# Modulation products in full fp32 from unsplit weights, in four column groups of TensorE

### Which function is being tuned?

```python
mp = _modulation(c_ctx[None], w_mod[layer], b_mod[layer])   # SiLU(cond) @ w_mod + b_mod, six parts
ms = _modulation(c, w_mod[layer], b_mod[layer])
hp = _modulate(xp, mp[0], mp[1])                            # x * (1 + scale) + shift
hs = _modulate(xs, ms[0], ms[1])
# layer 0: y = latent attention and retention; layer 1: y = short convolution
xp = _layer_norm(ALPHA * xp + mp[2] * yp, ln_g[layer, 0], ln_b[layer, 0])
hp = _modulate(xp, mp[3], mp[4])
# layer 0: f = dense SwiGLU; layer 1: f = top-2 of 8 SwiGLU experts
xp = _layer_norm(ALPHA * xp + mp[5] * fp, ln_g[layer, 1], ln_b[layer, 1])
```

### What was edited?

A modulation unit is no longer split. TensorE multiplies the raw fp32 weights with the raw fp32 conditions. The stationary operand is 32 columns (16 of each condition) in place of 128, and K block k of a unit writes to partitions 32k to 32k+31 of bank 6, so that the four blocks of a unit use four column groups; a chunk's second unit accumulates on its first. The selection matrices add four rows per condition in place of two. `raw` buffers of modulation units are freed by TensorE (semaphore `mod_used`, twice a unit), and the split buffers and their semaphores count the other units only. All waits on `w_used` are renumbered for that (left out below).

```diff
@@ -139,6 +139,24 @@
 assert FFN_UNITS % RAW == 0 and FFN_UNITS % SPLIT == 0
+IS_MOD = [name == "mod" for name, _, _ in STREAM]
+def split_no(n):
+    return n - sum(IS_MOD[:n])
+def mod_no(n):
+    return sum(IS_MOD[:n])
+def is_mod(n):
+    return n < U_MOE and IS_MOD[n]
 def dense_unit(u):
     return AT["ffn", u]
...
@@ -160,8 +178,8 @@
     parts["ident"] = np.eye(P, dtype=np.float32)
     parts["iota"] = np.broadcast_to(col, (P, P)).astype(np.float32)
     sel = np.zeros((P, 2, P), np.float32)
-    sel[[0, 32], 0] = 1.0
-    sel[[64, 96], 1] = 1.0
+    sel[[0, 32, 64, 96], 0] = 1.0
+    sel[[16, 48, 80, 112], 1] = 1.0
     parts["selrow"] = sel.reshape(P, -1)
     parts["selcol"] = np.ascontiguousarray(sel[:, :, 0])
     parts["decay_at"] = np.stack([i + 1, P - 1 - i, i, P - i], 1)
...
@@ -302,13 +320,11 @@
         R_GATE = region(8 * KB)
         gate_bc = place("gate_bc", [P, 2, D], F32, R_GATE)
         R_COND_T = region(4 * KB)
-        st_cond = place("st_cond", [P, KD, P], F32R, R_COND_T)
+        st_cond = place("st_cond", [P, KD, 32], F32, R_COND_T)
         mod_col = own("mod_col", [P, 8, KD, 2])
         cols0 = own("cols0", [P, 96])
         cols1 = own("cols1", [P, 112])
         cond_f = own("cond_f", [P, 16])
-        cond_hi = own("cond_hi", [P, 16], F32R)
-        cond_lo = own("cond_lo", [P, 16], F32R)
         small = own("small", [P, 64])
         lg = own("lg", [P, 16])
         dec = own("dec", [P, 4, HEADS])
...
@@ -422,17 +438,23 @@
             return k if e is None else e * per + k
 
         def act_split(act, n, e=None):
-            s = n % SPLIT
-            if n >= SPLIT:
-                act.wait_ge(sem("w_used"), val(n - SPLIT + 1, FFN_UNITS, e))
+            if is_mod(n):
+                return
+            no = split_no(n)
+            s = no % SPLIT
+            if no >= SPLIT:
+                act.wait_ge(sem("w_used"), val(no - SPLIT + 1, FFN_UNITS, e))
             for part, cols in enumerate(unit_parts(n)):
                 act.wait_ge(sem(f"raw_landed{n % RAW}_{part}"), val(16 * (n // RAW + 1), 16 * FFN_UNITS // RAW, e))
                 nc.scalar.copy(w_hi[:, s, cols], raw[:, n % RAW, cols]).then_inc(sem("w_hi_ready"), 1)
 
         def dve_split(dve, n, e=None):
-            s = n % SPLIT
+            if is_mod(n):
+                return
+            no = split_no(n)
+            s = no % SPLIT
             for part, cols in enumerate(unit_parts(n)):
-                dve.wait_ge(sem("w_hi_ready"), val(2 * n + part + 1, 2 * FFN_UNITS, e))
+                dve.wait_ge(sem("w_hi_ready"), val(2 * no + part + 1, 2 * FFN_UNITS, e))
                 nc.vector.tensor_tensor(w_lo[:, s, cols], raw[:, n % RAW, cols], w_hi[:, s, cols].bitcast(F32),
                                         ALU.subtract).then_inc(sem("w_ready"), 1)
 
...
@@ -506,8 +528,9 @@
         class Weights:
 
             def __init__(self, pe, n, e=None):
-                pe.wait_ge(sem("w_ready"), val(2 * n + 2, 2 * FFN_UNITS, e))
-                self.hi, self.lo = w_hi[:, n % SPLIT, :], w_lo[:, n % SPLIT, :]
+                no = split_no(n)
+                pe.wait_ge(sem("w_ready"), val(2 * no + 2, 2 * FFN_UNITS, e))
+                self.hi, self.lo = w_hi[:, no % SPLIT, :], w_lo[:, no % SPLIT, :]
 
             def used(self, ins):
                 ins.then_inc(sem("w_used"), 1)
...
@@ -541,7 +564,10 @@
                 for (nk, src), (part, cols) in zip(weight_unit(t, n, e), enumerate(unit_parts(n))):
                     if n >= RAW:
                         parts = part + 1 if cols.stop <= unit_parts(n - RAW)[part].stop else 2
-                        sp.wait_ge(sem("w_ready"), val(2 * (n - RAW) + parts, 2 * FFN_UNITS, e))
+                        if is_mod(n - RAW):
+                            sp.wait_ge(sem("mod_used"), 2 * mod_no(n - RAW) + parts)
+                        else:
+                            sp.wait_ge(sem("w_ready"), val(2 * split_no(n - RAW) + parts, 2 * FFN_UNITS, e))
                     dst = raw[:, n % RAW, cols].rearrange("p (k n) -> p k n", k=nk)
                     sp.dma_start(dst, src).then_inc(sem(f"raw_landed{n % RAW}_{part}"), 16)
 
...
@@ -691,12 +717,14 @@
                     if MOD_ORDER[place_ - 1] in GATES:
                         pe.wait_ge(sem("post_done"), MOD_POSTS[place_])
                 for half in halves:
-                    w = Weights(pe, AT["mod", g] + half)
+                    n = AT["mod", g] + half
                     for k in range(4):
-                        kc, cols = 4 * half + k, slice(k * 512, (k + 1) * 512)
-                        mm(ps[:, 6, :], st_cond[:, kc, :], w.hi[:, cols], start=kc == 0, stop=False)
-                        last = mm(ps[:, 6, :], st_cond[:, kc, :], w.lo[:, cols], start=False, stop=kc == KD - 1)
-                    w.used(last)
+                        if k % 2 == 0:
+                            pe.wait_ge(sem(f"raw_landed{n % RAW}_{k // 2}"), 16 * (n // RAW + 1))
+                        last = mm(ps[32 * k:32 * k + 32, 6, :], st_cond[:, 4 * half + k, :],
+                                  raw[:, n % RAW, k * 512:(k + 1) * 512], start=half == 0, stop=half == 1)
+                        if k % 2:
+                            last.then_inc(sem("mod_used"), 1)
 
             def mod_post(g, conds=(0, 1)):
 
...
@@ -759,7 +787,7 @@
             pe.wait_ge(sem("rows_in"), 16 * 6)
             nc.tensor.transpose(ps[:, 1, 0:91], vec_rows[0:91, 0, :], ident[0:91, 0:91])
             nc.tensor.transpose(ps[:, 1, 96:208], vec_rows[0:112, 1, :], ident[0:112, 0:112]).then_inc(sem("cols_ready"), 1)
-            pe.wait_ge(sem("cond_ready"), 4)
+            pe.wait_ge(sem("cond_ready"), 2)
             modulations(MOD_FIRST, flush=True)
             pe.wait_ge(sem("x_in"), 32)
             pe.wait_ge(sem("cols_done"), 2)
...
@@ -1393,7 +1421,7 @@
                 act.wait_ge(sem("act_step"), step[0])
 
             def mod_copy(g):
-                act.wait_ge(sem("w_used"), AT["mod", g] + 2)
+                act.wait_ge(sem("mod_used"), 4 * MOD_ORDER.index(g) + 4)
                 dst = gate_parts(g)[0] if g in GATES else mod_sums(g)
                 nc.scalar.copy(dst, ps[:, 6, :]).then_inc(sem("m4_ready"), 1)
 
...
@@ -1428,8 +1456,7 @@
                         nc.scalar.copy(hT[0][:, 4 * half:4 * half + 4, cols], out).then_inc(sem("hT_hi"), 1)
 
             act.wait_ge(sem("cond_turned"), 1)
-            chain(nc.scalar.activation(cond_f[:, :], ps[:, 0, 0:16], ACT.Silu))
-            nc.scalar.copy(cond_hi[:, :], cond_f[:, :]).then_inc(sem("cond_hi"), 1)
+            nc.scalar.activation(cond_f[:, :], ps[:, 0, 0:16], ACT.Silu).then_inc(sem("cond_in_sbuf"), 1)
             act.wait_ge(sem("cols_ready"), 1)
             nc.scalar.copy(cols1[:, :], ps[:, 1, 96:208]).then_inc(sem("cols_done"), 1)
             nc.scalar.copy(cols0[:, 0:91], ps[:, 1, 0:91]).then_inc(sem("cols_done"), 1)
...
@@ -1891,15 +1918,14 @@
                     if i < TILES - 1:
                         dve.wait_ge(sem("acc_out"), (TILES - 1) * k + i + 1)
                     else:
-                        dve.wait_ge(sem("w_used"), last_unit + 1)
+                        dve.wait_ge(sem("w_used"), split_no(last_unit) + 1)
                 return wait
 
 
-            dve.wait_ge(sem("cond_hi"), 1)
-            chain(tt(cond_lo[:, :], cond_f[:, :], cond_hi[:, :].bitcast(F32), ALU.subtract))
-            for g, (src, o) in enumerate(((cond_hi, 0), (cond_lo, 0), (cond_hi, 8), (cond_lo, 8))):
-                nc.vector.tensor_copy(st_cond[:, :, 32 * g:32 * g + 32],
-                                      src[:, o:o + 8].bitcast(F32).unsqueeze(2).broadcast_to([P, KD, 32])).then_inc(sem("cond_ready"), 1)
+            dve.wait_ge(sem("cond_in_sbuf"), 1)
+            for cond in (0, 1):
+                nc.vector.tensor_copy(st_cond[:, :, 16 * cond:16 * cond + 16],
+                                      cond_f[:, 8 * cond:8 * cond + 8].unsqueeze(2).broadcast_to([P, KD, 16])).then_inc(sem("cond_ready"), 1)
             split(0)
             dve.wait_ge(sem("cols_done"), 2)
             modulations(MOD_FIRST, flush=True)
...
```

More of the change, by code:

```diff
@@ L591, in get @@
                 pool.dma_start(dst, src).then_inc(sem(name), 16)
-            pool.wait_ge(sem("w_used"), 3)
+            pool.wait_ge(sem("mod_used"), 6)
             get(X[:, 0, :], t["x_prompt"][0], "x_in")
             get(X[:, 1:3, :], t["x_sample"][0].rearrange("(t p) d -> p t d", p=P), "x_in")
-            pool.wait_ge(sem("w_used"), 2 * len(MOD_FIRST))
+            pool.wait_ge(sem("mod_used"), 4 * len(MOD_FIRST))
             get(lg[:, 0:8], t["ret_decay_fwd"].broadcast_to([P, 8]), "dec_in")
@@ L649, in _ @@
                                                 ).then_inc(sem("rows_landed"), 16)
-                    pool.wait_ge(sem("w_used"), U_MOE + (N_EXP - 1) * FFN_UNITS + 1)
+                    pool.wait_ge(sem("w_used"), split_no(U_MOE) + (N_EXP - 1) * FFN_UNITS + 1)
                 else:
@@ L1446, in _ @@
```

(22 more changed lines are left out.)

### What does the profiler show before the change?

The page is one execution under the profiler, slowest core; times in us unless marked ns, Lnnn a source line. Parts: engine busy times, 40 slices in busy tenths (PEclk is TensorE's granted clock), DMA queues, the critical chain, the costliest instruction groups (busy, mean ns, idle before and its releaser), DMA issues.

```text
span 1832.8 us, 20709 instructions
## 1 busy us (share of the span) xinstructions
PE 1682.1 (92%) x7867; PEld 1388.7 (76%) x7867; DVE 1245.2 (68%) x1516; ACT 996.8 (54%) x1325; POOL 83.3 (5%) x98
## 2 busy tenths in 40 slices
PE   6889989899999978999799998999999989999991
PEld 5867767688778758997687777878887878888780
DVE  5565356745453357766655457989998988899895
ACT  5753354343333343444444435877777767787770
POOL 1003300110000000000000000000000000000002
PEclk9989999999999989999899999999999999999996
DMA  9543144396354335655255557999999999999993
GB/s 333 185 136 123 62 140 160 100 322 241 127 189 129 102 105 170 205 185 184 96 178 175 175 195 276 368 367 377 370 380 352 370 340 355 373 370 378 369 351 116
DMA packets 205244, 436.59 MB, mean 238 GB/s; under 512 B 13391, under 2 KB 46778, under 8 KB 205114
## 3 DMA queue, kind: packets, MB, share of 16 engines
q1 hardware_dynamic: 195050, 398.20, 61.9%
q0 software_dynamic: 8368, 30.42, 4.9%
q10 hardware_dynamic: 1696, 6.29, 0.9%
HBM read 426.59 MB, written 20.86 MB: 244 GB/s over the span
## 4 chain that ended last, share of the span: by engine, by line
PE 70%; DVE 11%; DMA 9%; ACT 6%; issue 4%; POOL 1%; SPq 0%; ACTq 0%; DVEq 0%; POOLq 0%
PE ps L517 21%; PE ps L519 20%; PE ps L518 20%; DVE w_lo L436 6%; DMA raw<-in_exp_gate 3%; ACT w_hi L430 3%; DMA raw<-in_exp_up 2%; DMA raw<-in_exp_down 2%; PE ps L697 2%; PE ps L698 1%; PE ps L1159 1%; ACT hf L1422 1%; DMA g_rows<-h_rows,row_at 1%; DVE prod_exp L2163 1%; PE ps L926 1%
## 5 line engine op out<-in xcount | busy, mean ns | idle before, releaser
L436 DVE TENSOR_TENSOR w_lo<-raw,w_hi 128x1024 fp32r<-128x1024 f32 (+1 forms) x760 | 895.1, 1216 | 243.9 <-ACT w_hi L430 236.5
L430 ACT CAST w_hi<-raw 128x1024 fp32r<-128x1024 f32 (+1 forms) x760 | 769.0, 1047 | 393.8 <-PE ps L519 261.2
L517 PE MATMUL ps<-w_hi,gT_hi 128*128 128x512 f32 x792 | 317.7, 401 | 18.8 <-issue 8.1
L519 PE MATMUL ps<-w_hi,gT_lo 128*128 128x512 f32 x792 | 311.3, 393 | 0.0
L518 PE MATMUL ps<-w_lo,gT_hi 128*128 128x512 f32 x792 | 311.0, 393 | 0.0
L517 PE MATMUL ps<-w_hi,prodT_hi 128*128 128x512 f32 x528 | 211.8, 401 | 8.8 <-DVE prod_dense L2163 5.2
L519 PE MATMUL ps<-w_hi,prodT_lo 128*128 128x512 f32 x528 | 207.4, 393 | 0.0
L518 PE MATMUL ps<-w_lo,prodT_hi 128*128 128x512 f32 x528 | 207.0, 392 | 0.0
L517 PEld LDWEIGHTS ps<-w_hi,gT_hi 128*128 128x128 f32 x792 | 150.3, 190 | 52.8 <-issue 11.4
L519 PEld LDWEIGHTS ps<-w_hi,gT_lo 128*128 128x128 f32 x792 | 150.2, 190 | 32.5
L518 PEld LDWEIGHTS ps<-w_lo,gT_hi 128*128 128x128 f32 x792 | 150.6, 190 | 29.6
(11 more groups left out here) (355 smaller groups left out, 1840.8 us busy)
## 6 DMA issues: line engine op xcount, KB each, us to landing
raw<-in_exp_gate SPq DMA_DIRECT2D x176, 512.0 KB, 5.7
raw<-in_exp_up SPq DMA_DIRECT2D x176, 512.0 KB, 5.7
raw<-in_exp_down SPq DMA_DIRECT2D x176, 512.0 KB, 5.3
raw<-in_w_mod SPq DMA_DIRECT2D x96, 512.0 KB, 4.8
y_rows<-in_exp_up POOLq DMA_DIRECT2D x8, 1536.0 KB, 28.3
raw<-in_w_in_conv SPq DMA_DIRECT2D x24, 512.0 KB, 6.0
raw<-in_ffn_gate SPq DMA_DIRECT2D x22, 512.0 KB, 5.0
raw<-in_ffn_up SPq DMA_DIRECT2D x22, 512.0 KB, 5.9
```

The lines of the kernel that those rows point to most:

```text
L430: nc.scalar.copy(w_hi[:, s, cols], raw[:, n % RAW, cols]).then_inc(sem("w_hi_ready"), 1)
L436: nc.vector.tensor_tensor(w_lo[:, s, cols], raw[:, n % RAW, cols], w_hi[:, s, cols].bitcast(F32), ALU.subtract).then_inc(sem("w_ready"), 1)
L517: nc.tensor.matmul(out, a[0], b[0], start=start, stop=False)
L519: return nc.tensor.matmul(out, a[1], b[0], start=False, stop=stop)
```

### What were the times without the change?

| | |
|---|---|
| time, median of 3 (lowest, highest) | 1839.3 us (1837.12, 1841.72) |
| profiled execution: span | 1832.8 us |
| TensorE busy | 1682.1 us, 92% |
| VectorE busy | 1245.2 us, 68% |
| ScalarE busy | 996.8 us, 54% |
| all splits, ScalarE (`w_hi`, L430), 760 pieces | 769.0 us |
| all splits, VectorE (`w_lo`, L436), 760 pieces | 895.1 us |
| loads of `w_mod`, 96 of 512 KB, issue to landing | 4.8 us |

### What was predicted before the run?

The prediction took mostly TensorE to bound the kernel where the change acts. From 1839.3 us, +4 for products and -24 for splits gave about 1819 us; it predicted 1818 us, range 1780 to 1872.

### What happened to the run time?

The edit cost 0.52% of the run time.

The changed kernel took 1849.2 us (median of 20 runs, 1844.1 to 1854.6), the kernel before 1839.5 us in the same sessions. The ratio is 1.0052, with a 95% interval of 1.0038 to 1.0066: slower by about 10 us, where 1818 us had been forecast. The profiled executions took 1846.7 and 1832.8 us.

The account below looks back on a forecast made before the run.

Parts of the forecast that it names:

- +4 us for the products: Chain up to 840 us: the modulation products' 54 us become about 58, as full fp32 products replace split ones.
- -24 us for splits no longer waited for: Chain up to 840 us: of 57 us held by splits, 20 to 25 us go; the sum takes 24.
- one product of full fp32 costs 0.87 us in series: Modulation products on TensorE: 512 columns, two instructions, about 0.43 us a step; four in series cost 3.5 us a unit.
- column groups overlap only by halves, 2.0 us a unit: Modulation units on TensorE: second half of one product overlaps first half of the next, 4 to 5 steps; held likeliest.
- time for full overlap, 1788 us: Modulation units: if the four column-group products overlap fully, about 1.0 us a unit and a kernel of about 1788 us.
- 20 to 25 us of the split waits would go from the chain: Of 57 us of splits on the chain to 840 us, this part goes; the rest belongs to units still split.
- a modulation split stands in the queue ahead: Convolution: it delays the splits the next unit waits for, 1.06 + 2.37 us in one such place.
- held buffers may cost a few us of load time: Modulation units hold their raw buffer until their products are done, which may cost a few us of load time.
- the step of 0.23 us: Modulation units before the change: the chain advances 0.23 us per split product at full clock, about 1.85 us a unit.
- The strongest way to the other side: Column groups do not overlap, the chain's 54 us grow to about 100, the early stage starves at low clock: about 1870 us.
- the chance of 0.25 for a slower kernel: Whole kernel: slower 0.25, against 0.68 for faster by over 0.3% and 0.07 for within 0.3%.

### Why was the prediction wrong?

The main cause of the 10 us is this. Modulation units, no longer split, hold their load buffers until TensorE has multiplied them, and the products, now half as long, no longer fill the time that TensorE spends waiting for splits; in the longer waits its clock falls to the lower level. By the traces that took back the 12 us gained at the front and 13.5 us more by the time the experts began. Four measurements carry it, beside the 1849.2 us of the changed kernel. With only ScalarE and VectorE no longer splitting ahead at the last modulation chunk of retention it took 1838.5 us. With only idle TensorE time in the convolution filled by useless products it took 1842.3. With buffers freed early by a copy it took 1834.1. With copies where held buffers cost, and splits done a unit earlier in the convolution, it took 1804 to 1805 us. Of that last gain 7 to 8 us do not need the change: the same earlier splits brought the kernel before from 1839.5 to 1832.2 us.

The forecast was the time before plus two terms: +4 us for the products and -24 us for splits no longer waited for. By the chain up to 840 us the two came to -25 and -14 us, which would make 1800 us. The other 49 us, an estimate from these shares, lie outside the sum: it put held buffers at nothing and had no term for the clock. That is the step that failed.

**That one product of full fp32 costs 0.87 us in series** was right: 16 instructions without column groups took 6.87 us, 0.43 us each.

**That column groups overlap only by halves, 2.0 us a unit,** was wrong; this term was mis-sized. A unit took 0.93 us, a 3.7-fold overlap, and on the chain up to 840 us the products went from 54 to 29 us, not to 58. The Trainium skill, "TensorE: Matmul & The Clock Gate", Part 3, gives 2.38x for three column tiles; that points the same way, with full fp32 and four tiles doing better in these runs. With this term put right the forecast would have been lower still, and further off. (The forecast's time for full overlap, 1788 us, is by its own terms 1839.3 - 25 - 24, about 1790.)

**That 20 to 25 us of the split waits would go from the chain** was too much: 14 us went. The splits that TensorE waits for in the convolution are those of the units *behind* the modulation. At one place of the stage they stand behind VectorE's elementwise chain (`conv_y`, then `w_lo`, ending at 716.7 us before and 716.2 us after). At the place that the forecast had read, `w_hi` at 803.12 us, ScalarE's split stands behind its copy of TensorE's results, and before that copy ScalarE had been idle:

```profile
802.75 0.48 ACT L1662 COPY conv_c<-ps 128x384 f32<-128x384 f32 x1 [3.68 <-PE ps L519]
803.12 3.89 ACT L430 CAST w_hi<-raw 128x1024 fp32r<-128x1024 f32 x4
```

No modulation split had delayed it. I read "a modulation split stands in the queue ahead" off a row that shows only that a split was waited for, not what it stood behind.

**That held buffers may cost a few us of load time** was named and not put into the sum. A load that starts late stops more than TensorE: ScalarE and VectorE are programmed to split two units ahead, and wait in order for it. In retention one such load of 5.4 us held back a mask product that had nothing to do with it. With the two engines' order changed, the ratio to the kernel before fell from 1.0052 to 0.9999, while the same order cost the kernel before 8 us (1847.7). Behind the convolution four modulation units in a row hold the three buffers; the load of `w_out_conv` then stands on the chain for 8.4 us:

```profile
830.85 1.92 PE ps L724 x16
832.80 0.48 SPq L572
833.33 8.39 DMA raw<-in_w_out_conv
841.74 1.05 ACT w_hi L449
842.82 1.24 DVE w_lo L458
844.10 0.80 PE ps L540
844.90 0.43 PE ps L541
```

**The clock was in no term of the sum.** The trace of before has it at a mean of 0.99 in the convolution, and I took the step of 0.23 us for granted. In the changed kernel the mean was 0.92. The five waits of the stage grew from 0.18 to 2.01 us each to 2.05 to 3.88 us; behind four of them the step was 0.32 us against 0.17, and behind the fifth (2.05 us, at 813 us) it stayed at 0.18. Filling the waits with 16 useless products each gave back 7 us. In retention 18 us ran at 0.50. The Trainium skill, "TensorE: Matmul & The Clock Gate", "Why this matters for your kernels", advises against idle gaps between bursts of matmuls; the trace agrees in that the clock was lower behind four of the longer waits and at 1.00 behind the shorter ones of the kernel before.

**The strongest way to the other side** (no overlap, 1870 us) was not what happened. Without overlap the kernel took 1883.9 us, 44 us above the kernel before where 31 had been reckoned. That 1849.2 us lies inside the forecast's range of 1780 to 1872 us is luck: its upper part and the chance of 0.25 for a slower kernel rested on this case, and the kernel became slower on other grounds.

What is left open: the split of the 7 us lost between the convolution and the experts. The late load accounts for 2.3 us at the first product of `w_out_conv`; behind it the granted clock is again lower (0.72 at 840 to 852 us), but no run took that place alone. How the 12 us of the front came about was not tested either. The two kernels with copies (all modulation units, or all but the first eight) differ by 4 us, and their traces put that behind the first product of the experts, where they do the same work.

### What carries over to other kernels?

Before making work on the busiest engine shorter, ask what runs beside it: if the next thing it waits for ends when it did before, the shorter work turns into idle time, and on TensorE idle time can cost again through the clock (here 7 us in one stage). When a stage between load and use is taken out, the buffers' lifetimes change, and with them how far ahead the in-order engines may be told to work; move the look-ahead with the change. Here the change alone cost 10 us and the same change with the look-ahead and the buffers put right gained 35, 7 to 8 of them by earlier splits that help without the change too.

### What did the runs show of the hardware?

Four full fp32 products of 512 columns, each on 32 columns of the array and to its own 32 partitions of one bank, run in nearly the time of one: sixteen instructions (two times four products) in 1.85 us against 6.87 us in series, in spite of each product being two instructions. And products whose result is thrown away can pay: 80 of them in TensorE's waits made the kernel 7 us faster.
